# Bias rows loaded in advance, one gate tile kept, and scatters and a gather moved between the first expert's gate tiles

### What does this kernel compute?

```python
logits = xt @ router_w + router_b
top_val, top_idx = top_k(logits, 4)
gate = softmax(top_val)
# for every expert e, on the tokens that chose it:
gu = x_e @ w_gu[e] + b_gu[e]             # 1024 -> 2048
glu, lin = min(gu[..., ::2], 7), clip(gu[..., 1::2], -7, 7)
y_e = (glu * sigmoid(1.702 * glu) * (lin + 1)) @ w_down[e] + b_down[e]
x = x + sum over experts of gate * y_e   # then the final RMSNorm
```

### What was edited?

The gate-and-up biases of all experts are loaded once, ahead of the expert stage, 32 rows of 4 KB in each of two places (`gate_rows`). A row is picked by a one-hot column (`chosen_row`, written by VectorE for each pair), and these matmuls now open an expert's sums. The first gate tile of the last pair is loaded once into a place of its own (`kept`), queued behind the eighth tile; in the last pair no load is made in its stead, only its semaphore is raised. Scatters 0 and 1 and the gather's first half stand between the first expert's gate tiles, the second half and scatter 2 behind them, scatter 3 behind the transposes. The last pair makes no gather. The first pair's gathers move into the loop over passes, behind all four sums of the down bias. The last two pairs are written out behind the loop.

```diff
@@ SyncE @@
-            def biases(pair, e, q):
-                sp.wait_ge(S("brow_used"), 2 * pair + q + 1)
-                if q:
-                    load(brow1, b_gu[bass.ds(e + 1, 1), :].rearrange("e (n f) -> (e n) f", n=4), "brow_in1")
-                else:
-                    for n in range(2):
-                        load(brow0[n], b_gu[bass.ds(e, 1), 1024 * n:1024 * (n + 1)], "brow_in0")
+            def kept_instead(pair, pp):
+                sp.wait_ge(S("tiles_used"), 12 * pair + 1)
+                sp.sem_inc(tile(pp, 0)[0], 16)
...
+            for n in range(2):
+                load(gate_rows[n], b_gu[:, 1024 * n:1024 * (n + 1)], "moe_rows_in")
...
-            rest(0, 0, 0, 4)
+            for n in range(4, 8):
+                weights(0, 0, 0, n)
+            load(kept, w_gu[:, 2 * FINAL, 0:4096], "kept_in")
+            rest(0, 0, 0, 8)
@@ TensorE @@
-            def gates_of(q, pair, quad, pp):
-
+            def gates_of(q, pair, quad, pp, last=False):
+                if q == 0:
+                    pe.wait_ge(S("row_chosen"), pair + 1)
+                for n in (0, 2, 1, 3):
+                    s = slice(64 * (n // 2), 64 * (n // 2) + 64)
+                    at = 32 * (1 + n // 2)
+                    mm(ps[s, 4 + n % 2, :], chosen_row[at:at + 32, q, :], gate_rows[n // 2][:, 512 * (n % 2):512 * (n % 2 + 1)], start=True, stop=False, skip_group_check=True)
                 pe.wait_ge(S("xg_copied"), 2 * pair + 2)
...
+                    if q == 0 and k == 4:
+                        scatter(1 - pp, (0, 1))
+                    if q == 0 and k == 6 and not last:
+                        pe.wait_ge(S("sel_made"), pair + 2)
+                        pe.wait_ge(S("pt_copied"), pair + 1)
+                        gather(0)
                     if k % 2 == 0:
-                        arrived, slot, count = tile(pp, 4 * q + k // 2)
-                        pe.wait_ge(arrived, 48 * quad + count)
+                        if last and q == 0 and k == 0:
+                            slot = kept
+                            pe.wait_ge(S("kept_in"), 16)
+                        else:
+                            arrived, slot, count = tile(pp, 4 * q + k // 2)
+                            pe.wait_ge(arrived, 48 * quad + count)
...
-                if q:
-                    pe.wait_ge(S("brow_in1"), 16 * pair + 16)
-                else:
-                    pe.wait_ge(S("brow_in0"), 32 * pair + 32)
-                for n in (0, 2, 1, 3):
-                    s = slice(64 * (n // 2), 64 * (n // 2) + 64)
-                    one, row = bias_row(q, n)
-                    ins = mm(ps[s, 4 + n % 2, :], one, row, start=False, stop=True, skip_group_check=True)
-                ins.then_inc(S("brow_used"), 1)
...
-                gates_of(0, pair, quad, pp)
-                pe.wait_ge(S("sel_made"), pair + 2)
-                pe.wait_ge(S("pt_copied"), pair + 1)
-                gather(0)
-                scatter(1 - pp, (0,))
+                gates_of(0, pair, quad, pp, last)
+                if not last:
+                    pe.wait_ge(S("xg_copied"), 2 * pair + 3)
+                    gather(1)
+                scatter(1 - pp, (2,))
                 transposed_act(0, pair)
-                scatter(1 - pp, (1,))
+                scatter(1 - pp, (3,))
 
                 gates_of(1, pair, quad, pp)
-                pe.wait_ge(S("xg_copied"), 2 * pair + 3)
-                gather(1)
-                scatter(1 - pp, (2,))
                 down_of(0, pair, quad, pp)
                 transposed_act(1, pair)
-                scatter(1 - pp, (3,))
-                down_of(1, pair, quad, pp)
+                down_of(1, pair, quad, pp, last)
 
             stay_awake(12)
             pe.wait_ge(S("act_step"), 4)
-            pe.wait_ge(S("sel_made"), 1)
-            gather(0)
             pe.wait_ge(S("pos_read"), 1)
-            pe.wait_ge(S("moe_rows_in"), 32)
-            gated_bias(0)
-            pe.wait_ge(S("xg_copied"), 1)
-            gather(1)
-            for bank in range(1, 4):
+            pe.wait_ge(S("moe_rows_in"), 64)
+            for bank in range(4):
                 gated_bias(bank)
             pe.wait_ge(S("passes_known"), 1)
             n = pe.value_load(passes[0:1, 0:1], min_val=1, max_val=T // slots)
             with pe.Fori(0, n) as b:
-                with pe.Fori(0, NE // 4) as i:
+                pe.wait_ge(S("sel_made"), NE // 2 * b + 1)
+                pe.wait_ge(S("y_copied"), NE * b + 1)
+                gather(0)
+                pe.wait_ge(S("xg_copied"), NE * b + 1)
+                gather(1)
+                with pe.Fori(0, NE // 4 - 1) as i:
                     for pp in range(2):
                         pair_of_experts(NE // 2 * b + 2 * i + pp, NE // 4 * b + i, pp)
+                pair_of_experts(NE // 2 * b + FINAL - 1, NE // 4 * b + NE // 4 - 1, 0)
+                pair_of_experts(NE // 2 * b + FINAL, NE // 4 * b + NE // 4 - 1, 1, last=True)
@@ VectorE, pair_of_experts @@
+                V.tensor_copy(chosen_row, one_of[:, bass.ds(e, 2)].unsqueeze(2).broadcast_to([P, 2, 64])).then_inc(S("row_chosen"), 1)
...
+                if not last:
+                    take_tokens(2 * pair + 2, 1 - pp, 0)
                 activation(0, pair)
-                take_tokens(2 * pair + 2, 1 - pp, 0)
+                if not last:
+                    take_tokens(2 * pair + 3, 1 - pp, 1)
                 act_columns(0, pair)
                 activation(1, pair)
-                take_tokens(2 * pair + 3, 1 - pp, 1)
                 act_columns(1, pair)
```

More of the change, by code:

```diff
@@ L260, in hybrid_block @@
         bdn = cst[0:32, K_M4 + P:K_M4 + P + 1024]
[L261 to L268, removed]
+        gate_rows = [cst[a:a + 32, K_M4 + P:K_M4 + P + 1024] for a in (32, 64)]
+        one_of = R[3][:, 928:960]
+        chosen_row = R[3][:, 0:P].rearrange("p (q s) -> p q s", q=2)
         nfb = cst[:, K_M4 + P + 1024:K_M4 + P + 2048]
@@ L277, in hybrid_block @@
         glu, sgm = R[6][:, 1024:1536], R[6][:, 1536:2048]
-        act_h, lin = R[3][:, 1024:1536], R[3][:, 1536:2048]
-        actT = [a.rearrange("p (c s) -> p c s", c=4) for a in (lora.rearrange("p c s -> p (c s)"), R[8][:, 0:512])]
+        lin, act_h = R[3][:, 1536:2048], glu
+        actT = [a.rearrange("p (c s) -> p c s", c=4) for a in (lora.rearrange("p c s -> p (c s)"), R[3][:, 1024:1536])]
+        kept = arena[:, 16384:20480]
+        FINAL = NE // 2 - 1
         slot_at = ((ring, 4096), (ring, 8192), (arena, 8192), (arena, 2048), (scr, 0), (scr, 4096), (scr, 8192), (ring, 0))
@@ L409, in _ @@
                 weights(0, 0, 0, n)
-            biases(0, 0, 0)
             sp.wait_ge(S("pj_ready"), 12)
@@ L416, in rest, with quads @@
                     weights(pair, e, pp, n)
-                    if n in (3, 7):
-                        biases(pair, e, n // 4)
-            rest(0, 0, 0, 4)
+            for n in range(4, 8):
+                weights(0, 0, 0, n)
+            load(kept, w_gu[:, 2 * FINAL, 0:4096], "kept_in")
+            rest(0, 0, 0, 8)
             rest(1, 2, 1)
-            with sp.Fori(1, NE // 4) as i:
-                for pp in range(2):
-                    rest(2 * i + pp, 4 * i + 2 * pp, pp)
+            def quads(b, first):
+                with sp.Fori(first, NE // 4 - 1) as i:
+                    for pp in range(2):
+                        rest(NE // 2 * b + 2 * i + pp, 4 * i + 2 * pp, pp)
+                rest(NE // 2 * b + FINAL - 1, 2 * FINAL - 2, 0)
+                kept_instead(NE // 2 * b + FINAL, 1)
+                rest(NE // 2 * b + FINAL, 2 * FINAL, 1, 1)
+            quads(0, 1)
             sp.wait_ge(S("passes_known"), 1)
@@ L428, in _ @@
                 with sp.Fori(1, n) as b:
-                    with sp.Fori(0, NE // 4) as i:
-                        for pp in range(2):
-                            rest(NE // 2 * b + 2 * i + pp, 4 * i + 2 * pp, pp)
+                    quads(b, 0)
             for q in range(2 * NT):
@@ L441, in _ @@
             mm, tr = nc.tensor.matmul, nc.tensor.transpose
-            for name, v in (("tiles_used", 8), ("brow_used", 2)):
+            for name, v in (("tiles_used", 8),):
                 pe.sem_inc(S(name), v)
@@ L994, in gates_of @@
                         ins = mm(ps[s, 4 + n % 2, :], xgT[:, pp, k, 64 * q:64 * q + 64], slot[:, 2048 * (k % 2) + 512 * n:2048 * (k % 2) + 512 * (n + 1)],
-                                 start=k == 0, stop=False, skip_group_check=True)
+                                 start=False, stop=k == KT - 1, skip_group_check=True)
                     if k % 2:
                         ins.then_inc(S("tiles_used"), 1)
-                if q:
-                    pe.wait_ge(S("brow_in1"), 16 * pair + 16)
-                else:
-                    pe.wait_ge(S("brow_in0"), 32 * pair + 32)
-                for n in (0, 2, 1, 3):
-                    s = slice(64 * (n // 2), 64 * (n // 2) + 64)
-                    one, row = bias_row(q, n)
```

(50 more changed lines are left out.)

### What did one profiled run look like?

How to read it: one execution, slowest core, us unless ns; L and a number is a source line. 1 busy time by engine, 2 the same in 40 slices (tenths; PEclk the granted TensorE clock), 3 DMA queues, 4 the chain that set the end, 5 groups by cost and what they waited for, 6 DMA issues and landing times.

```text
span 1485.2 us, 22950 instructions
## 1 busy us (share of the span) xinstructions
PE 1413.5 (95%) x9884; PEld 818.1 (55%) x9884; DVE 505.6 (34%) x954; ACT 301.9 (20%) x483; POOL 181.4 (12%) x60
## 2 busy tenths in 40 slices
PE   9999999999999999999999999898898998998987
PEld 8999889998987973333333333333333333333332
DVE  3783227483805642222222222211222222112223
ACT  5676455341304111001001001000010010000101
POOL 5676531001005500000000000000000000000000
PEclk9999999999999999999999999999999999999999
DMA  7645430211028389999999999999999999999994
GB/s 242 185 157 156 129 114 3 86 31 53 8 83 286 112 364 402 427 427 428 427 427 427 428 428 427 427 428 427 428 427 428 427 428 427 428 428 427 427 427 198
DMA packets 78384, 461.86 MB, mean 311 GB/s; under 512 B 5489, under 2 KB 47985, under 8 KB 53618
## 3 DMA queue, kind: packets, MB, share of 16 engines
q1 hardware_dynamic: 78322, 460.95, 76.2%
HBM read 459.88 MB, written 1.05 MB: 310 GB/s over the span
## 4 chain that ended last, share of the span: by engine, by line
PE 66%; DMA 26%; DVE 5%; issue 1%; ACT 1%; SPq 0%; DVEq 0%
PE ps L994 22%; DMA ring<-in_w_gate_up 14%; DMA arena<-in_w_gate_up 12%; PE ps L673 5%; PE ps L1025 5%; PE ps L485 4%; PE ps L486 4%; PE ps L487 4%; PE ps L1005 2%; PE ps L612 2%; PE ps L620 2%; PE ps L968 2%; DVE arena L1822 1%; PE ps L1012 1%; PE ps L976 1%
## 5 line engine op out<-in xcount | busy, mean ns | idle before, releaser
L1379 ACT ACTIVATE arena<-arena 128x512 f32<-128x512 f32 x32 | 20.2, 630 | 849.3 <-DVE arena L1816 849.3
L994 PE MATMUL ps<-ring,arena 128*64 128x512 f32 x768 | 174.8, 601 | 16.2 <-DMA ring<-in_w_gate_up 16.2
L994 PE MATMUL ps<-scr,arena 128*64 128x512 f32 x768 | 171.1, 595 | 15.2 <-DMA scr<-in_w_gate_up 15.2
L1816 DVE TENSOR_SCALAR arena<-ps 128x512 f32<-128x512 f32 x32 | 22.1, 692 | 443.5 <-PE ps L1005 443.5
L485 PE MATMUL ps<-scr_r 128*128 128x256 f32 x448 | 129.8, 290 | 2.0 <-DVE scr_r L1419 2.0
L1892 POOL TENSOR_TENSOR ring_r<-ring,scr_r 128x2048 fp32r<-128x2048 f32 x26 | 120.1, 4623 | 66.2 <-ACT scr_r L1101 66.1
L486 PE MATMUL ps<-scr_r 128*128 128x256 f32 x448 | 126.7, 283 | 0.0
L487 PE MATMUL ps<-scr_r,ring_r 128*128 128x256 f32 x448 | 126.6, 283 | 0.0
L994 PE MATMUL ps<-arena 128*64 128x512 f32 x512 | 113.9, 594 | 12.5 <-DMA arena<-in_w_gate_up 12.5
L994 PEld LDWEIGHTS ps<-ring,arena 128*64 128x64 f32 x768 | 53.5, 138 | 128.9 <-issue 100.4
L994 PEld LDWEIGHTS ps<-scr,arena 128*64 128x64 f32 x768 | 54.6, 137 | 124.8 <-issue 108.7
(11 more groups left out here) (395 smaller groups left out, 1905.6 us busy)
## 6 DMA issues: line engine op xcount, KB each, us to landing
ring<-in_w_gate_up SPq DMA_DIRECT2D x48, 2048.0 KB, 32.0
scr<-in_w_gate_up SPq DMA_DIRECT2D x48, 2048.0 KB, 32.0
arena<-in_w_gate_up SPq DMA_DIRECT2D x32, 2048.0 KB, 33.5
ring<-in_w_down SPq DMA_DIRECT2D x24, 2048.0 KB, 35.9
scr<-in_w_down SPq DMA_DIRECT2D x24, 2048.0 KB, 35.8
ring<-in_w_in SPq DMA_DIRECT2D x37, 1024.0 KB, 5.2
arena<-in_w_down SPq DMA_DIRECT2D x16, 2048.0 KB, 35.9
ring<-in_proj_a SPq DMA_DIRECT2D x4, 1024.0 KB, 6.2
```

Of the source, the lines that this page charges most:

```text
L994: ins = mm(ps[s, 4 + n % 2, :], xgT[:, pp, k, 64 * q:64 * q + 64], slot[:, 2048 * (k % 2) + 512 * n:2048 * (k % 2) + 512 * (n + 1)], start ...
```

### How fast was the old version?

| | before |
|---|---|
| median of 3 runs, us | 1485.68 |
| profiled execution's own time, us | 1486.95 |
| its span, us | 1485.2 |
| granted TensorE clock, mean | 0.995 |
| PE busy, us | 1413.5 |
| DVE busy, us | 505.6 |
| HBM read, MB | 459.88 |

### What was predicted before the run?

The prediction took DMA transfers to bound the expert stage. Start +2.3, kept tile -4.9 and bias rows -6 us land the last tile 8.6 us earlier; 1485.7 - 8.6 + 0.5 for written-out loop code gives about 1477.5 us, range 1472.5 to 1482.5.

### Did it help?

Slower: a run takes 1.4% more time than it did.

| | before | after |
|---|---|---|
| median, us | 1485.45 (4 runs) | 1508.05 (4 runs, 1502.89 to 1508.7) |
| ratio to before | 1 | 1.0136, 95% interval 1.0124 to 1.0149 |
| span of the profiled execution, us | 1485.2 | 1506.9 |
| PE busy, us | 1413.5 | 1434.8 |
| HBM read, MB | 459.88 | 459.88 |

A forecast was written before the change was run, and what follows sets the result against it.

The forecast's parts named there:

- new order inside a pair: Expert stage: moved scatters, gathers and biases fit TensorE's 4.9 us of slack per tile, saving nothing until the last pair.
- The strongest way to slower: Waits for chosen tokens between gate tiles use up 4.9 us of slack and 0.5 more per pair; near 1492 us, chance 0.03.
- The start, +2.3 us: Expert stage's beginning: four bias sums, then two gathers with copies, make tile 8 issue 2.3 us later.
- The kept tile, -4.9 us: After tiles 4 to 7 are issued, transfers pause, losing about 6.7 us; a tile queued there saves 4.9 us.
- The bias rows, -6 us: End of the transfers: single-row loads on one or two DMA engines lag 6 us; spreading over 32 rows saves that.
- The tail, some 4 us shorter: After tile 3 of the last pair, TensorE loses a bias, gather and scatter, some 4 us, so can follow earlier transfers.

### Why was the prediction wrong?

It said 1477.5 us, faster by 8 us; it was 1508.05, slower by 22.6. The main cause: a pair's own path through TensorE grew from 54.3 to 58.3 us, of which 1.8 us is the wait for the one-hot column, and the stage's start came 10 us later. With the column alone written ahead of the output copies the kernel took 1489.1 us, with the first gathers alone put back 1500.9, and with both 1485.3, the time of the kernel before.

**That the new order inside a pair lands in TensorE's 4.9 us of slack and costs nothing (failed).** This is the step that broke, in two ways. What the new order adds to a pair was never priced. And the slack was read from one stretch in the middle, where TensorE already waits for the stream, and taken for every pair.

What it adds is 4.0 us a pair, by the pair lengths of kernels with one part after another put back. The column, which VectorE writes behind two output copies, is 1.8 of it (58.34 to 56.52 us). Scatters and gathers moved are 1.2 (56.52 to 55.33), mostly as the last scatter no longer stands between the second expert's transposes and its down matmuls, where TensorE now waits 0.97 us for the activations' copy. The last 1.0 (55.33 to 54.32) is mostly the second expert's bias, whose four matmuls took 1.09 us from four row groups and take 1.93 from two. At three pair starts the clock was down, 1.7 us more each. The Trainium skill's "TensorE: Matmul & The Clock Gate" (Part 3: Packing small matmuls) says that tiles at different row positions run at the same time; this trace agrees with those two numbers, 1.09 and 1.93.

**How much slack there was.** TensorE starts with eight tiles in hand, 39 us of transfers. Before, it worked that lead off in some six pairs at 54.3 us and then ran at the stream's 59.4. From the first pair's transposes to the last pair's it took 862.5 us where its own path would have taken 15 x 54.32 = 814.8: 47.7 us of slack in all, about 3.2 a pair and not 4.9. The new order added 15 x 4.02 us and 5.1 at the lower clock, 65.4 in all. That is 17.6 more than the slack, and by as much this part of the stage grew; the later start and a shorter end (10.0 - 5.9) make up the rest. At 58.3 to 60 us a pair beside 59 of the stream TensorE kept half of its lead to the end: the last tile landed near 1472 and was taken up at 1491.7. Hence the DMA engines at full rate and no wait for them. A smaller growth fits into the slack: the kernel before, with a wait of 1.7 us set in at each pair's start, lost nothing (1486.05 us, ratio 1.0003, 0.9993 to 1.0012). By the same sum any 1.2 us less a pair would have taken back most of the 17.6 (my estimate), so the column is the largest piece of the growth and not the only one that could have been left out.

**The strongest way to slower** named this very mechanism, waits that use up the slack, but with a wrong place (between the gate tiles, for chosen tokens; it was the column at the pair's start), a chance of 0.03, and 1492 us. The diff could have told it: it puts a VectorE copy first in a pair and a TensorE wait on it there, and in the kernel the output copies of the pair before stand ahead of that copy.

**The start, +2.3 us (mis-sized).** The first tile was used 10.0 us later. The sum's own terms, four bias sums and two gathers with their copies from 543.7 on, give 552.7 and not 553.3, a small slip. What was missing is larger. The gathers were counted at 2 us each; they ran at 1.2 GHz and took 3.8. The opening bias matmuls of the first pair were not in the sum, and their column stands behind the gathers' copies: 0.9 us of wait and 3.7 of matmuls at that clock. With the first gathers put back the first tile was used 7.5 us earlier, and the kernel took 7.1 us less by the medians. One of its four executions took 1509.45 at a clock of 0.986, the others about 1501 at 0.992 to 0.993, so the start's share is known to a few microseconds only.

**The kept tile, -4.9 us (mis-sized).** It was loaded into the hole behind tile 7, but the later start kept that hole open, and scatters and a gather ahead of the second expert's tiles free the fifth slot 25.3 us behind the first and not 21.1, which opens a second hole of 4.5 us (both numbers from the kernel with start and column mended, that is, with the first gathers put back and the column written ahead of the outputs). There, keeping the tile was worth 2.8 us by the medians (1485.3 for 1488.1). With the old order as well, both holes are dents and the kernel takes 1481.3; no run took the tile out there.

**The bias rows, -6 us (right in size, off the path).** The trickle of 7 us at the end is down to 1 in the changed kernel. Where the stream binds, a pair takes 58.83 us in the kernels without the bias loads and 59.36 in those with them, 0.53 us a pair or 8 over fifteen. The changed kernel never gets to that bound. That few DMA engines carry the single-row loads was inferred from the trickle's rate and bytes and from this gain; no run set those loads apart. The Trainium skill's "DMA: Bandwidth & Descriptors" (Why a DMA increments its semaphore by 16 and not by 1) says that a load is spread over the largest number of engines, up to 16, that divides the slowest dimension of both its sides, which makes four of a four-row load. The trickle at 16 to 66 GB/s, less than four sixteenths of the full 427, does not speak against that.

**The tail, some 4 us shorter (right in size, but it could not follow).** From the end of the last pair's fourth tile to the end it took 47.5 us for 51.7, 4.2 less. That did not let TensorE follow an earlier stream all the way: with start, column and order mended the last weight landed some 9 us earlier than before, and the kernel ended 4.2 us earlier (1481.3 for 1485.5), as in the last pair TensorE no longer waited for DMA and its own path held the end.

### What carries over to other kernels?

Where two engines share a stage, compare the full path of one round through each (waits and order included) and how much work is loaded ahead, not busy shares: a few microseconds a round cost nothing until the lead outlasts the stage, and then all of them. When a change lets a waiting engine depend on an in-order one in a new place, look at what stands ahead of the new instruction in that engine's order; moving one 0.23 us copy ahead of two others was worth 19 us here. A load put in a hole pays only if the slots behind it come free as early as before, and a stream that ends earlier pays only as far as the engine behind it can follow.

### What did the runs show of the hardware?

- TensorE's granted clock fell to its lower level (0.50, 1.2 GHz) with only short idle stretches ahead of it. In the changed kernel it fell at about 547.3, behind waits of at most 0.7 us and matmuls of 32 rows, and stayed down for 17 us, in which TensorE was busy 15.3. At three of the fifteen pair starts behind the first, where a wait of 1.75 us stands ahead of matmuls of 32 rows, the first tile took 5.35 us and not 3.65; at the other twelve the same wait stood there and it did not. What exactly brings the clock down stays open: in the profiled execution of the kernel before it fell too, for 3.5 us from 551.5, and in those of three variants (the old order back; the kernel before with a wait set in; start and column mended and no tile kept) it did not fall at the start at all.
- A full DMA rate is no sign of a bound: the changed kernel moved 428 GB/s in the middle of the expert stage, and its chain holds 0% DMA.
